# Turning a pair's probabilities ahead of the next pair's scores, in the attention of a four-layer network

## The edit

In both loops over pairs, in TensorE's instruction list, `turn_probs` of pair i-2 is placed ahead of `scores` of pair i instead of behind it. The instructions, their operands and the lists of the other engines stay as they are.

```diff
@@ mixer (layers 0 and 1)
+                    if i < 10:
+                        turn_probs(L, i - 2)
                     if i < 8:
                         scores(L, i, i // 2)
-                    if i < 10:
-                        turn_probs(L, i - 2)
                     if i >= 3:
                         values(L, i - 3)
@@ local_attention (layers 2 and 3)
                 for i in range(7):
+                    if 2 <= i < 6:
+                        turn_probs(L, i - 2)
                     if i < 4:
                         scores(L, i, i)
-                    if 2 <= i < 6:
-                        turn_probs(L, i - 2)
                     if i >= 3:
                         values(L, i - 3)
```

## The program it belongs to

```python
logits = jnp.einsum('bnqkgd,bnjkd->bnkgqj', qb, kk)
logits = jnp.where(mask, logits, -jnp.inf)
m = jnp.maximum(jnp.max(logits, axis=-1, keepdims=True), sink)
e = jnp.exp(logits - m)
probs = e / (jnp.sum(e, axis=-1, keepdims=True) + jnp.exp(sink - m))
out = jnp.einsum('bnkgqj,bnjkd->bnqkgd', probs, vv)
...
x = layer_norm(alpha * x + a @ w_o, g, b)
```

## Where the time went without the edit

| what | value |
|---|---|
| time, median of 3 runs | 2503.7 us (2499.52 to 2504.68) |
| the profiled execution: its time, its span | 2498.37 us, 2496.6 us |
| TensorE busy, share of the span | 2312.3 us, 93% |
| VectorE, ScalarE busy | 1741.3 us (70%), 1378.2 us (55%) |
| granted TensorE clock, whole span | 0.961 |
| layer 0, from 47 to 94 us: TensorE busy, granted clock | 29.57 of 47 us, 0.78 |
| layer 3's local attention, 2236 to 2260 us: TensorE busy, granted clock | 19.03 of 24 us, 0.73 |
| layer 0: starts of VectorE's `scores` (L1716), pairs 3 to 7 | 66.61, 75.20, 79.99, 84.57, 89.15 us |
| layer 0: starts of `exps` (L1299), pairs 3 to 7 | 68.41, 76.69, 81.27, 85.84, 90.42 us |
| layer 0: `turn_probs` of pair 1, pair 2 (start, duration) | 66.75, 1.54 us; 75.03, 1.54 us |
| layer 0: TensorE's scores of pair 4, pair 5, pair 6 (start, duration) | 73.44, 1.66 us; 77.98, 0.93 us; 80.94, 0.93 us |
| layer 3: starts of VectorE's `scores` of pairs 2 and 3 | 2241.13, 2243.88 us |

### Its profile

One profiled execution on the slowest core, in us unless ns is written; L12 is line 12 of the kernel. 1 busy time (PEld: TensorE's weight loads), 2 busy tenths in 40 slices (PEclk: granted clock), 3 DMA queues, 4 the chain that ended last, 5 costly groups with the idle time before them and its releaser, 6 DMA issues. The chain is left out here.

```text
span 2496.6 us, 32651 instructions
## 1 busy us (share of the span) xinstructions
PE 2312.3 (93%) x12508; PEld 1932.3 (77%) x12508; DVE 1741.3 (70%) x1845; ACT 1378.2 (55%) x1419; POOL 58.1 (2%) x72
## 2 busy tenths in 40 slices
PE   7799998689999999999999999598899999888998
PEld 5589986567878787877878776487679978776997
DVE  5555555558888888888888896557547666764775
ACT  5433333537777777777777775353545455343543
POOL 2000000000000000000000030000000000000000
PEclk9899999889999999999999999889899998989999
DMA  9345553229999999999999998231225543122551
GB/s 386 153 171 186 187 186 125 95 89 362 362 378 361 373 361 377 362 382 355 374 357 382 353 389 331 94 112 58 97 89 186 186 156 118 68 77 86 186 187 47
DMA packets 81784, 573.37 MB, mean 230 GB/s; under 512 B 9536, under 2 KB 9648, under 8 KB 15968
## 3 DMA queue, kind: packets, MB, share of 16 engines
q1 hardware_dynamic: 76304, 545.82, 58.4%
q0 software_dynamic: 5376, 26.11, 2.8%
HBM read 564.03 MB, written 17.83 MB: 233 GB/s over the span
## 5 line engine op out<-in xcount | busy, mean ns | idle before, releaser
L514 DVE TENSOR_TENSOR w_lo<-raw,w_hi 128x2048 fp32r<-128x2048 f32 x508 | 1165.4, 2300 | 454.2 <-ACT w_hi L509 452.9
L509 ACT CAST w_hi<-raw 128x2048 fp32r<-128x2048 f32 x508 | 969.0, 1910 | 592.6 <-PE bank L745 587.1
L745 PE MATMUL bank<-w_hi,xT_hi 128*128 128x512 f32 x1184 | 476.4, 402 | 11.4 <-DVE xT_lo L1671 5.8
L745 PE MATMUL bank<-w_lo,xT_hi 128*128 128x512 f32 x1184 | 471.3, 398 | 0.0
L745 PE MATMUL bank<-w_hi,xT_lo 128*128 128x512 f32 x1184 | 470.2, 397 | 0.0
L745 PE MATMUL bank<-xT_hi,w_hi 128*128 128x256 f32 x1344 | 382.1, 284 | 16.4 <-DVE xT_lo L1674 14.2
L745 PE MATMUL bank<-xT_lo,w_hi 128*128 128x256 f32 x1344 | 381.4, 284 | 0.0
L745 PE MATMUL bank<-xT_hi,w_lo 128*128 128x256 f32 x1344 | 381.2, 284 | 0.0
L745 PE MATMUL bank<-w_hi,aT_hi 128*128 128x512 f32 x864 | 348.6, 403 | 8.3 <-DVE aT_lo L1742 4.8
L745 PE MATMUL bank<-w_lo,aT_hi 128*128 128x512 f32 x864 | 341.8, 396 | 0.0
L745 PE MATMUL bank<-w_hi,aT_lo 128*128 128x512 f32 x864 | 341.3, 395 | 0.0
(11 more groups left out here) (310 smaller groups left out, 1763.5 us busy)
## 6 DMA issues: line engine op xcount, KB each, us to landing
raw<-in_wu_eg SPq DMA_DIRECT2D x112, 1024.0 KB, 7.2
raw<-in_wu_eu SPq DMA_DIRECT2D x112, 1024.0 KB, 7.1
raw<-in_wu_ed SPq DMA_DIRECT2D x112, 1024.0 KB, 7.2
raw<-in_wu_up SPq DMA_DIRECT2D x44, 1024.0 KB, 4.8
raw<-in_wu_ffn_gu SPq DMA_DIRECT2D x28, 1024.0 KB, 4.8
raw<-in_wu_in SPq DMA_DIRECT2D x28, 1024.0 KB, 4.8
raw<-in_wu_down SPq DMA_DIRECT2D x22, 1024.0 KB, 4.8
raw<-in_wu_ffn_d SPq DMA_DIRECT2D x14, 1024.0 KB, 4.8
```

Of the source, the lines that this page charges most:

```text
L509: nc.scalar.copy(w_hi[:, place(i), :], src).then_inc(*E.hi.mark("unit", i))
L514: nc.vector.tensor_tensor(w_lo[:, place(i), :], raw[:, i % RAW, :], w_hi[:, place(i), :].bitcast(F32), ALU.subtract) \
L745: mm = nc.tensor.matmul(o, l[i], r[j], start=(first and n == 0), stop=(last and n == 2), skip_group_check=not lone)
```

## Forecast, written ahead of the run

A chain through three engines, not TensorE, was taken to bound the loops; 6.5 to 11 us in two layers and 4.4 to 5.8 in two summed to 22 to 34, taken as 25: 2528 us, range 2517 to 2540.

## On the chip

The edit cost 1.4% of the run time.

| | before | changed |
|---|---|---|
| time, median | 2504.19 us (2499.52 to 2506.62, 4 runs) | 2539.83 us (2536.87 to 2541.78, 4 runs) |
| profiled span | 2496.6 us | 2537.8 us |
| granted clock over the span | 0.961 | 0.952 |

The ratio is 1.0144, 95% interval 1.0126 to 1.0161: the kernel is 35.6 us slower. The two profiled spans differ by 41.2 us, a little more, as the profiled execution of before lies at the fast end of its own spread.

The account below looks back on a forecast made before the run.

Parts of the forecast that it names:

- What bounds the stretch: In the loops over pairs, a chain through three engines sets the pace, 4.58 us a step in layer 0; TensorE's scores lie beside it.
- What the change puts on the path: In both loops, the next pair's scores would wait for turn_probs, hence for normalise and for ScalarE's copy.
- A late step of layers 0 and 1: Pairs 5 to 7: a step of 5.5 us, 1 us more each, up to 2.4 us more at the low clock.
- The full-clock term: Late steps of layers 0 and 1: 5.5 us a step, 1 us more for each of pairs 5 to 7.
- The sum is 22 to 34 us; I take 25: Whole kernel: 6.5 to 11 us in each of two layers, 4.4 to 5.8 in each of two with local attention.
- the low-clock end of the sum: Upper end of the total loss, 34 us, with scores at 1.65 us and turning at 1.54 us.
- The local attention: Exps of pair 3 moves from 2246.41 to 2251 or 2252 us; 4.4 to 5.8 us a layer, in two layers.
- Nothing gives it back: Behind the loops, no lost time is regained, as the output projection waits for the last pair.
- The way to the other side: Late steps stay set by heads_rest, delayed scores fit before it, clock stays high: near 2502 us; within 0.2% 0.05, faster 0.02.

## Looking back

### Why the prediction was right in direction and small in size

The main cause: the change moved TensorE's scores from a place beside the chain onto it, which made each late step longer, and in these longer steps TensorE was granted its lower clock, which lengthened turning and scores on the chain once more. Making the scores twice cost 0.6 us in the old order and 19.7 us in the new. With TensorE's waits filled by short matmuls, which brought the granted clock from 0.53 to 1.00 in layer 0's late steps, the changed kernel took 2516.5 us in place of 2539.8. Of the 35.6 us, about 13 are the order's at the full clock, and 22 to 23 went with the low clock (an estimate, good to a few us, as the fills also quickened some early pieces and delayed others). Only the order differs between the two kernels, so the lower clock followed from it; which feature of the longer step brings the clock down is not shown.

- **What bounds the stretch.** The prediction said that in the loops a chain through three engines sets the pace, TensorE's scores lying beside it, with 4.58 us a step. Right: doubling the scores left the steps of the kernel before at 4.58 us, and so did a clock of 1.00 in place of 0.88.
- **What the change puts on the path.** It said that the next pair's scores would wait for the turning, hence for `normalise` and for ScalarE's copy, which comes behind `exps`. Right: in the changed kernel each late turning waited 2.3 us for that copy, and VectorE 2.2 us for the scores. With the copy placed ahead of `exps` in the changed kernel it took 2515.2 us.
- **A late step of layers 0 and 1.** It reckoned 5.5 us at the full clock, 1 us more than before, and up to 2.4 us more at the low one. The full-clock term was right, measured at 5.49 us with the waits filled. In layer 0 the step itself took 6.89 us, 2.31 us more: the low clock held in nearly all of it, turning 1.51 us in place of 0.85 and scores 1.65 in place of 0.93.
- **The step that failed: "The sum is 22 to 34 us; I take 25".** It took a figure near the low end of its own range, as if TensorE kept the clock of before. The term that it mis-sized is the late steps: at 1 us more for each of pairs 5 to 7 they make 6 us in layers 0 and 1 together, and they took 12.9 us more (6.0 and 6.9), 2.3 us each but for 1.4 at layer 0's pair 5. The clock was itself a result of the change: in layer 0's late steps the granted clock fell from 0.88 to 0.53. The Trainium skill, TensorE: Matmul & The Clock Gate, section Loop structure matters more than you think, says that a long DMA wait between every matmul of a loop leaves the matmuls running cold. The waits here are for ScalarE's copy and only 2.3 us long, and the clock was 0.53 all the same. Nor would the low-clock end of the sum have been enough: it says 34 us (its own terms add up to 21.4 and 34.6), and the four loops lost 38.4.
- **What the sum left out or had too small.** It ended with `exps` of the last pair. In layer 0 the last turnings and value products behind it were slower too, 2.1 us more (12.09 us later against 10.01), in layers 2 and 3 0.8 us each. And layer 1's pairs 3 and 4 were late by 3.4 and 3.0 us more, where layer 0's were 2.9 and 1.1. The forecast had 2 to 3 us for pair 3 and 1.3 for pair 4. The layers lost 12.1, 13.5, 6.4 and 6.4 us, against 6.5 to 11 and 4.4 to 5.8 forecast.
- **The local attention.** `exps` of pair 3 was to come at 2251 or 2252 us by the clock of the old trace, from 2246.41; it came at 2251.98 after taking off the 36.4 us by which layer 3 began later. Right, at the low-clock end again.
- **Nothing gives it back.** Right in the main: of the 41.2 us between the two profiled spans, 38.4 arose inside the four loops over pairs. By the same landmarks the changed kernel fell behind by another 4.4 us between the loops, most of it (3.1) between those of layers 1 and 2, and behind the last loop it made up 1.6. No run shows why.
- **The way to the other side** (late steps set by `heads_rest` all the same, TensorE denser and at a high clock) did not come about: VectorE waited 2.2 us for the scores in each late step, and the clock went the other way.

### What to carry to other kernels

When an engine's list is reordered, ask of each piece which wait it now stands behind, and follow that wait round until it closes. A group of matmuls that was ready early and is put behind one that waits for the newest data joins the ring with its full duration. Where the new order makes each turn longer, size TensorE's pieces at the low clock too, for the ring is priced by what the change does to the clock as well. Filling the wait helped here when the fill was shorter than the wait, and cost time when it was longer. Doubling the suspected piece in both orders is a cheap test of whether it stands on the path.

### What the runs showed of the hardware

Two sizes of one fill make the case for measuring first: with 4.3 us of matmuls in a step of the changed kernel TensorE ran at 0.98 and was busy all the time, and the kernel took 2561.8 us; with 1.7 us the granted clock was 1.00 from 83 to 102 us as well, and it took 2516.5 us. Unfilled, with one wait of 2.3 us (by the turning's bracket) in each step of 6.89 us, the clock stayed at the lower level from step to step, 0.53 in this stretch. The length of that one wait doesn't tell the two orders apart: in the kernel before, the late turnings waited 1.77, 0.39 and 2.62 us, in steps of 4.58 us, and the granted clock was 0.88.

```profile
83.63 0.85 PE L807 MATMUL bank<-cst,arena 128*128 128x128 f32 x6 [1.77 <-ACT arena L1310]
...
88.21 0.85 PE L807 MATMUL bank<-cst,arena 128*128 128x128 f32 x6 [0.39 <-ACT arena L1310]
...
92.79 0.85 PE L807 MATMUL bank<-cst,arena 128*128 128x128 f32 x6 [2.62 <-ACT arena L1310]
```
